# The first pieces of an input projection taken token tile by token tile, with a gain row spread by matmuls and another order of pieces

### What does this kernel compute?

```python
def rms_norm(x, g):
    y = xf * lax.rsqrt(jnp.mean(xf * xf, axis=-1, keepdims=True) + EPS)
    return (y * g.astype(jnp.float32)).astype(x.dtype)
```

### What does the change do?

It has four parts.

- The gain arrives as one row in one partition. VectorE writes a row of ones, and TensorE spreads the gain into two PSUM banks with two one-row matmuls; the four first norms read it from there in two halves. ScalarE's squares go to unused memory and each normed tile gets a buffer of its own.
- The order of pieces becomes fv0, fv1, fq0, fq1, fk0, fk1, c00, c01, c10, c11, nq0, nq1, pool, win. The hand-placed work moves with it: `narrow` after fq0 as before, the transposes of the compression net after nq0, its second layer after nq1, the scores after pool. The target `Fb` of `compress_blocks` moves from `arena` to `tok`.
- On TensorE, fv0 is multiplied one token tile at a time; the transposes of tiles 2 and 3 stand between its groups. ScalarE now copies piece 0 before it rounds tile 1.
- SyncE loads pieces 0, 1 and 2 ahead of the small slices.

```diff
@@ order of pieces
+        piece("fv0", [(0, cols(win, O["fv"], 256))], [("T", t, 0, 256, "act") for t in range(NT)])
+        piece("fv1", [(0, cols(win, O["fv"] + 256, P)), (P, cols(win, O["vsl"], P))],
+              [("T", t, 0, 256, "act") for t in range(NT)])
         two("fq0", win, O["fq"])
         pair("fq1", win, O["fq"] + 256, O["kcm"])
         two("fk0", win, O["fk"])
         pair("fk1", win, O["fk"] + 256, O["vcm"])
-        two("pool", win, O["pool"], "dve")
-        two("nq0", win, O["nq"])
...
+        two("nq0", win, O["nq"])
         pair("nq1", win, O["nq"] + 256, O["ksl"])
-        piece("fv0", [(0, cols(win, O["fv"], 256))], [("T", t, 0, 256, "act") for t in range(NT)])
...
+        two("pool", win, O["pool"], "dve")
@@ SyncE
-            load_piece(0)
+            for n in range(RAW):
+                load_piece(n)
...
-            for n in range(1, KEY["out0"]):
+            for n in range(RAW, KEY["out0"]):
                 load_piece(n)
-                if n == 4:
+                if n == KEY["c00"]:
 
                     sp.wait_ge(cum_done, 2)
@@ ScalarE
-            act.dma_start(gbc[:, :], g_mix.to_broadcast([P, D])).then_inc(gain_full, 16)
+            act.dma_start(gbc[0:1, :], g_mix).then_inc(gain_full, 16)
...
+            first_square(0)
+            first_square(1)
+            norm_hi(NX, ahi, 0)
+            first_square(2)
+            split(0)
+            norm_hi(NX + 1, ahi, 1)
+            first_square(3)
+            norm_hi(NX + 2, ahi, 2)
+            norm_hi(NX + 3, ahi, 3)
             split(1)
+            dense(KEY["fv0"])
+            dense(KEY["fv1"])
...
-                    act.wait_ge(pooled_done, 2)
                     a.activation(gtok[:, kv, :], ps[6 + kv][0:2 * N_CMP, 0:CMP_HID], ACT.Gelu_apprx_tanh)\
@@ VectorE
+                if q < NT:
+                    for b in range(2):
+                        c = slice(512 * b, 512 * b + 512)
+                        ins = v.scalar_tensor_tensor(dst[:, c], src[:, c], stat[:, 2, q:q + 1], gain[b][:, :],
+                                                     ALU.mult, ALU.mult)
...
-            dve.wait_ge(gain_full, 16)
...
+            v.memset(one_row, 1.0).then_inc(one_set, 1)
+            dve.wait_ge(gain_mm, 1)
...
+            first_norm(0)
+            first_norm(1)
+            norm_lo(NX, alo, ahi, 0)
+            first_norm(2)
+            norm_lo(NX + 1, alo, ahi, 1)
+            split(0)
+            first_norm(3)
+            norm_lo(NX + 2, alo, ahi, 2)
+            norm_lo(NX + 3, alo, ahi, 3)
             split(1)
@@ TensorE
+            pe.wait_ge(one_set, 1)
+            pe.wait_ge(gain_full, 16)
+            for b in range(2):
+                ins = mm(gain_ps[b][:, :], one_row, gbc[0:1, 512 * b:512 * b + 512], start=True, stop=True)
+            ins.then_inc(gain_mm, 1)
             pe.wait_ge(ident_in, 16)
+            for t in range(2):
+                norm_transposes(NX + t, tok[:, t, :])
+            pe.wait_ge(lo_done, 1)
             for t in range(NT):
-                norm_transposes(NX + t)
-            pe.wait_ge(ntp_lo, 2 * NT)
-            dense(0)
+                pe.wait_ge(ntp_lo, 2 * (t + 1))
+                if t == 2:
+                    pe.wait_ge(h_done, NT)
+                token_group(KEY["fv0"], t)
+                if t < 2:
+                    norm_transposes(NX + t + 2, tok[:, t + 2, :])
+            dense(KEY["fv1"])
+            dense(KEY["fq0"])
```

More of the change, by code:

```diff
@@ L388, in build @@
         half_set = sem("half_set")
+        one_set = sem("one_set")
+        gain_mm = sem("gain_mm")
         bf_done = sem("bf_done")
@@ L832, in _ @@
                          ACT.Copy).then_inc(fhi_done, 1)
-            dense(2)
+            dense(KEY["fk0"])
             act.wait_ge(cum_mm, 1)
@@ L840, in _ @@
                          ACT.Copy).then_inc(fhi_done, 1)
-            for n in range(4, KEY["out0"]):
+            for n in range(KEY["c00"], KEY["out0"]):
                 dense(n)
@@ L853, in _ @@
                         .then_inc(gT_done, 1)
-                if key == "fv0":
+                if key == "nq1":
                     act.wait_ge(kv2_mm, 2)
@@ L859, in _ @@
                                  ACT.Copy).then_inc(kc_done, 1)
-                if key == "fv1":
+                if key == "pool":
                     for b in range(2):
@@ L1051, in by_lane, with norm @@
                 return ap.rearrange("t (q k) -> t q k", k=KD)
-            def norm(q, src, dst=None):
+            def norm(q, src, dst=None, gain=None):
                 if q == N3:
@@ L1156, in _, with first_norm @@
             dve.wait_ge(half_set, 3)
[L1157 to L1164 removed]
+            v.memset(one_row, 1.0).then_inc(one_set, 1)
+            dve.wait_ge(gain_mm, 1)
+            def first_norm(t):
+                norm(NX + t, X[:, t, :], tok[:, t, :], gain_ps)
+            first_norm(0)
[7 more added lines that the diff above has]
+            norm_lo(NX + 3, alo, ahi, 3)
             split(1)
+            dense(KEY["fv0"])
+            dense(KEY["fv1"])
             dve.wait_ge(sm_hi, 2)
@@ L1197, in _ @@
             dve.wait_ge(cumrow_in, 32)
-            link(v.memset(Ub[:, 0:16], 0.0))
-            link(v.memset(Sa[:, 0:16], 0.0))
-            link(v.memset(Sb[:, 0:16], 0.0))
-            for n in range(4, KEY["out0"]):
+            for n in range(KEY["c00"], KEY["out0"]):
+                if ORDER[n] == "pool":
+                    dve.wait_ge(gT_mm, 1)
+                    link(v.memset(Ub[:, 0:16], 0.0))
+                    link(v.memset(Sa[:, 0:16], 0.0))
+                    link(v.memset(Sb[:, 0:16], 0.0))
                 dense(n)
-                if ORDER[n] == "fv0":
+                if ORDER[n] == "nq1":
                     dve.wait_ge(kv2_mm, 2)
@@ L1210, in _ @@
                     ins.then_inc(vc_done, 1)
-                if ORDER[n] == "fv1":
+                if ORDER[n] == "pool":
                     HB = NSA_R * NT
@@ L1573, in dense, with token_group @@
                     ins.then_inc(grp_done, 1)
+            def token_group(n, t):
+                hi, lo = (x[:, n % SPLIT, :].rearrange("p (k n) -> p k n", k=KD) for x in (whi, wlo))
+                tc, g = slice(t * P, (t + 1) * P), of_piece[n][t]
+                w = groups[g][4]
+                for k in range(KD):
+                    ins = three(ps[g % DRING][:, 0:w], ahi[:, k, tc], alo[:, k, tc], hi[:, k, 0:w], lo[:, k, 0:w],
+                                k == 0, k == KD - 1)
+                ins.then_inc(grp_done, 1)
             def norm_transposes(q, src=None):
@@ L1617, in _ @@
             ins.then_inc(cum_mm, 1)
-            for n in range(3, KEY["out0"]):
+            for n in range(KEY["fk1"], KEY["out0"]):
                 dense(n)
-                if ORDER[n] == "nq1":
+                if ORDER[n] == "nq0":
                     pe.wait_ge(gelu_done, 2)
```

54 lines of the change are left out of this document (23 added, 31 removed).

### What did one profiled run look like?

How to read it: one execution, slowest core, us unless ns; L and a number is a source line. 1 busy time by engine, 2 the same in 40 slices (tenths; PEclk the granted TensorE clock), 3 DMA queues, 4 the chain that set the end, 5 groups by cost and what they waited for, 6 DMA issues and landing times.

```text
span 893.8 us, 13109 instructions
## 1 busy us (share of the span) xinstructions
PE 809.7 (91%) x4768; PEld 660.6 (74%) x4768; DVE 526.9 (59%) x778; ACT 462.9 (52%) x673; POOL 173.9 (19%) x163
## 2 busy tenths in 40 slices
PE   2999889979999999999999985979999999999980
PEld 2687779978777999998778982747777777777750
DVE  5323742357655253552255346858998898889852
ACT  4335343257655233542243122348787778878842
POOL 2900000000000000000000000102564466446521
PEclk8899999889999999999999996879999999999995
DMA  9505371000004432554210277399999999999826
GB/s 273 135 1 149 115 209 48 1 0 2 1 4 140 164 120 74 163 169 138 95 47 2 100 301 275 107 362 343 389 384 385 375 387 377 376 378 388 309 50 205
DMA packets 68052, 168.48 MB, mean 189 GB/s; under 512 B 7878, under 2 KB 48134, under 8 KB 55718
## 3 DMA queue, kind: packets, MB, share of 16 engines
q1 hardware_dynamic: 62312, 150.16, 46.0%
q0 software_dynamic: 4544, 13.98, 6.6%
q10 hardware_dynamic: 1152, 3.74, 1.2%
HBM read 154.21 MB, written 13.63 MB: 188 GB/s over the span
## 4 chain that ended last, share of the span: by engine, by line
PE 81%; DVE 7%; ACT 4%; DMA 3%; issue 2%; POOL 1%; POOLq 0%; ACTq 0%; DVEq 0%
PE ps L1536 20%; PE ps L1538 20%; PE ps L1537 20%; PE ps L1722 5%; PE ps L1680 4%; PE ps L1697 3%; DVE wlo L1039 2%; ACT whi L715 2%; PE ps L1675 1%; PE ps L1816 1%; PE ps L1583 1%; DMA xod<-tok,yidx 1%; DVE tok L1064 1%; PE ps L1782 1%; DMA tok<-h3d,xidx 1%
## 5 line engine op out<-in xcount | busy, mean ns | idle before, releaser
L1039 DVE TENSOR_TENSOR wlo<-raw,whi 128x2048 fp32r<-128x2048 f32 x34 | 77.9, 2292 | 144.6 <-ACT whi L715 144.5
L1536 PE MATMUL ps<-whi,mhi 128*96 128x512 f32 (+2 forms) x352 | 131.0, 372 | 7.6 <-DVE wlo L1039 4.6
L1538 PE MATMUL ps<-whi,mlo 128*96 128x512 f32 (+2 forms) x352 | 130.4, 370 | 0.0
L1537 PE MATMUL ps<-wlo,mhi 128*96 128x512 f32 (+2 forms) x352 | 129.6, 368 | 0.0
L591 POOL TENSOR_TENSOR stat<-stat,half 128x1 f32<-128x1 f32 x18 | 9.9, 553 | 516.7 <-DVE stat L1057 516.7
L1047 DVE TENSOR_TENSOR wlo<-arena,whi 128x2048 fp32r<-128x2048 f32 x40 | 91.6, 2291 | 21.6 <-ACT whi L728 21.6
L1536 PE MATMUL ps<-whi,ahi 128*128 128x256 f32 (+1 forms) x352 | 99.7, 283 | 0.0
L715 ACT ACTIVATE whi<-raw 128x2048 fp32r<-128x2048 f32 x34 | 64.9, 1909 | 67.1 <-PE ps L1538 67.1
L1538 PE MATMUL ps<-whi,alo 128*128 128x256 f32 (+1 forms) x352 | 99.4, 282 | 0.0
L1537 PE MATMUL ps<-wlo,ahi 128*128 128x256 f32 (+1 forms) x352 | 99.3, 282 | 0.0
L728 ACT ACTIVATE whi<-arena 128x2048 fp32r<-128x2048 f32 x40 | 76.8, 1919 | 31.6 <-PE ps L1538 31.6
(11 more groups left out here) (283 smaller groups left out, 1691.8 us busy)
## 6 DMA issues: line engine op xcount, KB each, us to landing
arena<-in_exp_w_gate SPq DMA_DIRECT2D x30, 1024.0 KB, 11.8
arena<-in_exp_w_up SPq DMA_DIRECT2D x17, 1024.0 KB, 12.6
raw_a<-in_exp_w_down SPq DMA_DIRECT2D x16, 1024.0 KB, 12.0
raw<-in_exp_w_up SPq DMA_DIRECT2D x15, 1024.0 KB, 11.2
arena<-in_exp_w_down SPq DMA_DIRECT2D x9, 1024.0 KB, 13.6
raw<-in_exp_w_down SPq DMA_DIRECT2D x7, 1024.0 KB
raw<-in_w_in SPq DMA_DIRECT2D x5, 1024.0 KB, 5.6
raw<-in_w_in SPq DMA_DIRECT2D x10, 512.0 KB
```

Source lines behind the costliest of these rows:

```text
L1039: v.tensor_tensor(wlo[:, n % SPLIT, :], raw[:, n % RAW, :], whi[:, n % SPLIT, :].bitcast(F32), ALU.subtract).then_inc(lo_done, 1)
L1536: mm(out_, ahi_, bhi_, start=first, stop=False)
L1537: mm(out_, ahi_, blo_, start=False, stop=False)
L1538: return mm(out_, alo_, bhi_, start=False, stop=last)
```

### How fast was the old version?

| what | value |
|---|---|
| median of 3 runs | 892.27 us (891.23 to 895.56) |
| profiled execution, device time | 895.6 us |
| its span | 893.8 us |
| mean granted clock of TensorE | 0.951 |
| TensorE (matmul) busy | 809.7 us, 91% of the span |
| VectorE busy | 526.9 us, 59% |
| ScalarE busy | 462.9 us, 52% |
| share of the chain that ended last: TensorE, VectorE, ScalarE, DMA | 81%, 7%, 4%, 3% |

### What happened to the run time?

The edit hardly moved the run time (+0.3%).

The changed kernel takes 895.95 us (median of 20 runs) against 893.32 us for the kernel before (median of 20 runs beside it): the ratio is 1.003, with a 95% interval of 1.002 to 1.0041. That is 2.7 us more (1.8 to 3.7), above what the runs need to see a difference, and inside the 4.5 us that the prediction called no change. The forecast difference was +1.35 us. One of the twenty executions of the changed kernel took 1103.64 us, at a mean granted clock of 0.701; the ratio and its interval leave it out, and the median of the other nineteen is 895.46, 2.1 us above.

What follows compares the result with a forecast made beforehand. TensorE was taken as the bound, busy for nine tenths of the span. -2.4 us at the start and +3.75 in the c pieces, all else at nothing, made +1.35 on 892.3: 893.6 us, range 888 to 898.

Steps and rivals of the forecast that it cites:

- two main terms: fv0 tile by tile at the start, 2.4 us won; c pieces moved up against fk1, 3.75 us lost.
- The start: Piece fv0 tile by tile: first product at 20.4 instead of 25.17, end at 37.1, 2.4 us won.
- The compression stage: c pieces right behind fk1: waits of about 4 us ahead of c01 and c10, 3.75 us lost.
- The gain row: Row and two matmuls replace the block: landing at 4.7, gain ready at 8.3 to 8.4, 0.1 us later.
- 2 x 0.64 against 1.28, no difference: First norms on VectorE: two halves reading the gain from PSUM cost the same as one whole norm.
- The pooling arithmetic: VectorE's work of some 10.5 us behind pool, covered by TensorE's work: nothing; without that cover 8.3 us.
- A: Rival, 10%: row lands early, TensorE's clock stays up at the start, c pieces at full clock; -5.65 us, 886.6.
- B: Rival, 14%: row lands as late as the block, VectorE starts 3.5 us later; +4.85 us, 897.1.
- C: Rival, 6%: nothing overlapped, tiling gains under 1 us, compression loss stands; 895 to 896, within 0.5%.
- nothing behind the attention's start is edited: Premise: only the first 190 us of TensorE's work need be considered.

Runs made afterwards that it cites:

- e8: The changed kernel with fv0 multiplied as one piece behind all transposes; median 897.45 us, ratio to the kernel before 1.0035 to 1.0071.
- e4: The changed kernel with 18 unused identity products keeping TensorE busy ahead of fv0; median 893.44 us, ratio to the kernel before 0.9985 to 1.0011.
- e2: The changed kernel with only the new order of pieces: gain block, untiled fv0, old load sequence; 898.19 us, ratio to the kernel before 1.0026 to 1.0059.
- e7: e4 with the gain loaded as a block again instead of the row; median 892.65 us, ratio to the kernel before 0.9987 to 1.0012.
- e1: The kernel before with the gain row, its matmuls and the half norms alone; median 895.43 us, ratio to the kernel before 1.0002 to 1.0035.
- e5: The changed kernel with nq0 ahead of c00, scores kept ahead of win, second layer between pool's groups; 895.63 us, ratio to the kernel before 1.0021 to 1.0041.
- e6: e5 with the 18 identity products of e4 ahead of fv0; median 893.37 us, ratio to the kernel before 0.999 to 1.0015.
- e10: The kernel before with unused identity products in TensorE's three gaps at the start; median 891.45 us, ratio to the kernel before 0.9966 to 1.0001.
- e3: The changed kernel with nq0 ahead of c00 and the scores within win, behind its first group; 899.11 us, ratio to the kernel before 1.0044 to 1.0073.
- e9: e6 with the gain block, and ScalarE's small copy ahead of its split of the next piece; 886.79 us, ratio to the kernel before 0.991 to 0.9948.
- e11: e9 without the 18 identity products; median 887.46 us, ratio to the kernel before 0.9917 to 0.9962.
- e12: e9 with the gain row in place of the block; median 888.24 us, ratio to the kernel before 0.9921 to 0.9963.

### Why was the prediction right?

The verdict (within 0.5%, 76%) and its two main terms held.

- **The start.** First product at 20.4 forecast, 20.64 measured, at half speed as said. fv0's end was forecast at 37.1, and ScalarE takes its last group at 36.65. Against 38.86, with 0.6 us more work done, that is some 2.8 won; over the whole way to the attention it is 2.9 (1.8 and 1.1 above). Forecast were 2.4. e8 has 2.8 for the tiling, e4 has 2.5 for the half speed (2.8 forecast); the two sets of transposes took 0.96 and 0.79 us instead of 1.2 each.
- **The compression stage.** 4 us of waiting ahead of c01 forecast, 3.96 measured; fk1 to nq0 in 23.3 us forecast, 23.15 measured; 3.75 lost forecast, 3.6 measured. c10 starts 14.2 us behind fk1's end, as forecast (80.1 to 94.3). It waited 2.76 us instead of 4.4, because c01 ran at half clock from 108.2 on and ended some 1.4 us later than at full clock; that stretch the prediction didn't have, and it cost nothing. The one that it did have, 3.4 us on c10, came, and so did the 1.6 ahead of nq0 (100.1 to 101.7 in the prediction's own clock). That the extra stretch fell into a wait, and not on c11, is luck: by the prediction's own count it could have cost 1.3 us more. e2 shows the cost without the start.
- **The gain row.** Landing at 4.7 forecast, 4.95 measured; 3.6 us for its matmuls forecast, 3.75 measured; together 8.7 instead of 8.3 to 8.4. The fixed cost of about 2.0 us in the Trainium skill ("DMA: Bandwidth & Descriptors", "Anatomy of one DMA — SWDGE (gpsimd) path"), from which the prediction estimated a gain ready at 6.8, did not decide: the row had landed 3.8 us behind its issue at 1.18, beside 2 MB of x. That section is on DMAs that GpSimd issues, and this one was ScalarE's. The row costs 0.7 us at the first product (e7) instead of 0.1. Most of it is that VectorE starts at 8.73 with the row and at 8.07 with the block: 0.3 to 0.4 us of landing and matmuls that the sum lacks, and a block that lands earlier in e7 than it did before (8.26). The other mis-sized term is "2 x 0.64 against 1.28, no difference": the pair that reads PSUM takes 1.41 us.
- **The pooling arithmetic** is covered as said: TensorE has no wait between nq0 and the attention.
- **The rivals.** A wanted a clock kept up by the gain's matmuls and first transposes; it was not, and in e4 it takes 18 more products, which end 1.2 us ahead of the first one. B wanted a landing from 7.8 on; it was 4.95. C wanted under 1 us for the tiling; e8 has 2.8.

What the sum lacks is 1.3 us: +1.35 forecast, +2.7 measured by the ratio; by the median of the nineteen it lacks 0.8. At the attention the profiles stand at +0.68 (2.9 won, 3.6 lost), so the two terms were together 0.7 too dear, not too cheap. In the profiles the rest lies behind the step "nothing behind the attention's start is edited". That is so, but the clock's stretches there are not the same: the changed kernel's profile has one more, within 440 to 460. e1, e2, e4, e5, e6, e8 and e10 have it as well, but have less at half speed later (0.89 over 465 to 600, against 0.87 in the changed kernel and in the one before); e3, e7, e9, e11 and e12 don't have it. No edit separates them, and as one kernel alone comes at levels up to 4.6 us apart, it may be the execution and not the kernel. What places it stays open, and so it isn't shown that the measured difference lies there. The level of the forecast was 1 us low besides, as the three times shown had a median of 892.27, and twenty have 893.3.

### What carries over to other kernels?

Read a move as a change of cover: the pair of pieces that waits for a chain of splits is not repaired by an earlier start. The 21.8 us of work that had hidden the chain were worth 3.6 us in this stage, and the tiling 2.8 (e8). When a stage is reordered, look at every engine's queue for a small instruction that now stands behind a large one; one copy of 0.2 us in the wrong place cost 5 us (e6 against e12). And a pause of TensorE has to be priced twice, once as idle time and once as what the clock does behind it; cheap products in a gap can buy that back (2.5 us in e4, not settled in e9 against e11). And before two single traces are set against each other, look at how the executions of one kernel spread: here over 4.8 us, with the same instructions.

### What did the hardware show that I had not expected?

- Behind a pause of 2.17 us TensorE ran at a mean clock of 0.53 for 11 us though it was busy without a gap (e5, 156 to 167); without the pause it had the full clock over 150 to 175 (e9) and 150 to 164 (e12). In e3 it had a mean clock of 0.54 for 30 us in which it never paused.
- The clock column read 1.00 over 20 to 26 us of the changed kernel while its products were 0.21 us apart; in e4 they were 0.12 apart under the same reading. The spacing tells the speed where the column doesn't.
- A norm step that reads the gain from PSUM in two halves takes 1.41 us, one that reads it from SBUF whole 1.28.
- Where the clock falls behind the attention differs between kernels whose instructions there are the same, by 1.8 us within 440 to 460 alone. The kernel before itself ran at 890.7 to 895.5 us, with mean granted clocks from 0.964 down to 0.951.
